# A two-layer transformer pair on eight cores: the input stage with bias from the host and attention units among the projection tiles

## The diff under test

The host lays out the position bias with the masks, ready to add (for query rows 0-127, for rows 128-255, and for the compressed keys), and the one-hot matmul, the HBM round trip, the flips and the masking on GpSimd are gone. The k and v tiles come earlier in the order of weights; the loads at the start are in another order. Attention is cut into six units of 1024 logits a row (two for the first query block, one branch each with all 8 heads; four for the second, each a branch with 2 heads of each group) and one for the compressed keys; their logits, transposes and products stand between or inside the projection tiles. Matmuls of the two groups, which use different halves of the array, alternate. GpSimd forms the remainder of tiles 2, 5, 8, ... from the first on, with nothing between. The gate logits are taken from the unnormed x and scaled in the sigmoid. The 8 output tiles give token-major rows of 512 columns, whose norm uses 16 matmuls with a diagonal to turn back, as the third norm did already. The TensorE issues 12 matmuls on zeros at the start and 4 after the output tiles.

```diff
+MASKS, N_MASKS = layout([("gate_rows", 48), ("near", N_HEADS * P), ("far", N_HEADS * TX), ("blocks", 2 * N_HEADS * N_CMP)])
...
+        "near": placed(pos[:P], pos[:P], pos[:P]),
+        "far": placed(pos[P:], pos, pos),
+        "blocks": np.stack([placed(pos[qt * P:(qt + 1) * P], starts + 31, starts).reshape(P, N_KV, REP, N_CMP) for qt in range(2)], 2).reshape(P, -1),
...
+            gain = slice(0, KEPT["ident"][0])
+            sp.dma_start(kept_sb[:, gain], kept[:, gain]).then_inc(param_loaded, 16)
+            halves = [slice(half * KD // 2, (half + 1) * KD // 2) for half in range(2)]
+            sp.dma_start(hx1[:, halves[0]], x_t[:, halves[0]]).then_inc(x_loaded, 16)
             load_tile(w1_in, 0, 0)
-            gain = slice(KEPT["mix_pre"][0], KEPT["mix_pre"][0] + KD)
-            sp.dma_start(kept_sb[:, gain], kept[:, gain]).then_inc(param_loaded, 16)
-            for half in range(2):
-                chunks = slice(half * KD // 2, (half + 1) * KD // 2)
-                sp.dma_start(hx1[:, chunks], x_t[:, chunks]).then_inc((x_loaded, x_loaded2)[half], 16)
-            before, after = slice(0, gain.start), slice(gain.stop, N_KEPT)
-            sp.dma_start(kept_sb[:, before], kept[:, before]).then_inc(first_loaded, 16)
+            sp.dma_start(hx1[:, halves[1]], x_t[:, halves[1]]).then_inc(x_loaded2, 16)
+            load_tile(w1_in, 1, 1)
+            load_tile(w1_in, 2, 2)
+            after = slice(gain.stop, N_KEPT)
             sp.dma_start(kept_sb[:, after], kept[:, after]).then_inc(first_loaded, 16)
-            load_tile(w1_in, 1, 1)
+            load_tile(w1_in, 3, 3)
             sp.dma_start(first_sb, first).then_inc(first_loaded, 16)
-            sp.dma_start(oh_tab[0:32, :], rel).then_inc(first_loaded, 16)
-            sp.dma_start(masks_sb, masks).then_inc(first_loaded, 16)
-            for t in range(2, Z1):
+            near = slice(0, MASKS["far"][0])
+            far = slice(near.stop, N_MASKS)
+            for t in range(4, Z1):
                 load_tile(w1_in, t, t)
-                if t >= 6 and t % 2 == 0 and t < 6 + 16:
-                    j = (t - 6) // 2
-                    sp.dma_start(cmp_w[:, j, :], w1_cmp[j]).then_inc(cmp_loaded, 16)
+                if t == 5:
+                    sp.dma_start(masks_sb[:, near], masks[:, near]).then_inc(near_loaded, 16)
+                elif t == 6:
+                    sp.dma_start(masks_sb[:, far], masks[:, far]).then_inc(far_loaded, 16)
+                elif 8 <= t < 16:
+                    sp.dma_start(cmp_w[:, t - 8, :], w1_cmp[t - 8]).then_inc(cmp_loaded, 16)
             for t in range(KD):
...
-            pool.wait_ge(pool_filled, NEG_ROW)
-            split_low(pool, 2, None, (2,))
-            pool.wait_ge(brow_ready, 1)
-            pool.dma_start(bias_rows, brow[0:N_HEADS, :]).then_inc(bias_moved, 16)
-            pool.wait_ge(bias_moved, BROW_STORED)
-            rows = bias_rows.tensor
-            pool.dma_start(bias_up, bass.AP(tensor=rows, offset=0, ap=[[1, P], [512, N_HEADS], [1, 3 * P]])).then_inc(bias_moved, 16)
...
-            pool_splits(3, 22)
-            pool.wait_ge(bias_ready, 6)
-            pool.wait_ge(first_loaded, 80)
-            by_all = lambda v, n: v.unsqueeze(1).to_broadcast([P, N_HEADS, n])
-            pool.tensor_tensor(bias_near, bias_t[:, :, P:2 * P], by_all(maskv("keys")[:, 0:P], P), ALU.add).then_inc(key_masked, 1)
-            for qt in range(2):
-                c0 = 159 - qt * P
-                pool.tensor_tensor(bias_cmp[:, :, qt, :], bias_t[:, :, c0:c0 + 16 * N_CMP - 15:16], by_all(maskv("cmp_keys"), N_CMP),
-                                   ALU.add).then_inc(key_masked, 1)
-            pool.wait_ge(key_masked, 3)
-            pool.tensor_tensor(bias_t[:, :, 0:TX], bias_t[:, :, 0:TX], by_all(maskv("keys"), TX), ALU.add).then_inc(key_masked, 1)
-            pool_splits(22, B_FFN + RAW_UP)
+            pool_splits(2, B_FFN + RAW_UP)
...
+            def keep_busy():
+                for bank in POST_BANKS[1]:
+                    pe.matmul(psum[:, bank, :], zeros[:], kept_sb[:, 0:512], start=True, stop=True)
...
+            def in1(k, a=0, b=KD):
+                slot = (B_IN1 + k) % RING
+                if a == 0:
+                    tile_split(pe, B_IN1 + k)
+                    if k >= BODY:
+                        pe.wait_ge(in1_ready, in1_free(k))
+                for c in range(a, b):
+                    if k == 0:
+                        pe.wait_ge(x_split, 4 * X_RAW0 + c // 2 + 1)
+                    for n, (w, x) in enumerate(((w_hi, x_hi), (w_hi, x_lo), (w_lo, x_hi))):
+                        mm = pe.matmul(psum[:, in1_bank(k), 0:TX], w[:, slot, c * P:(c + 1) * P], x[:, c, 0:TX],
+                                       start=(c == 0 and n == 0), stop=(c == KD - 1 and n == 2))
+                if b == KD:
+                    mm.then_inc(tiles_used, 1)
...
-            def bias_flip(n):
-                if n == 0:
-                    pe.wait_ge(bias_moved, BIAS_LOADED)
-                    pe.wait_ge(brow_ready, 1)
-                elif n == 1:
-                    pe.wait_ge(gates_ready, 1)
-                else:
-                    pe.wait_ge(bias_ready, n - 1)
-                pe.matmul(psum[:, BIAS_BANKS[n], :], const("flip"), bias_up.rearrange("p h k -> p (h k)")[:, n * 512:(n + 1) * 512],
-                          start=True, stop=True).then_inc(bias_turned, 1)
-
...
+            def logits(u):
+                qt, b, pair = UNITS[u]
+                nk = P * (qt + 1)
+                if u == 0:
+                    pe.wait_ge(in1_ready, ZKS + 1)
+                else:
+                    pe.wait_ge(logits_read, u)
+                    if u == 1:
+                        pe.wait_ge(in1_ready, ZKW + 1)
+                    elif u == 5:
+                        pe.wait_ge(cmp_hid_ready, 2)
+                for n in range(REP // (qt + 1)):
+                    i = 2 * pair + n
+                    for g in range(N_KV):
+                        half = slice(g * HD, (g + 1) * HD)
+                        mm = pe.matmul(psum[:, g, n * nk:(n + 1) * nk], z1[half, ZQ + i, qt * P:(qt + 1) * P],
+                                       z1[half, (ZKS, ZKW)[b], 0:nk], start=True, stop=True)
+                mm.then_inc(logits_sum, 1)
...
+            def turn(u, part):
+                batch = 2 * u + part
+                if batch > 0:
+                    pe.wait_ge(turned_copied, batch)
+                if part == 0:
+                    pe.wait_ge(probs_ready, u + 1)
+                qt = UNITS[u][0]
+                z = unit_z[:, u % 3, :]
+                for n in range(4):
+                    c = (part * 4 + n) * P if qt == 0 else n * TX + part * P
+                    mm = pe.transpose(psum[:, TURN_BANK, n * P:(n + 1) * P], z[:, c:c + P], const("ident"))
+                mm.then_inc(turned, 1)
...
+            def attend(u):
+                qt, b, pair = UNITS[u]
+                pe.wait_ge(turned_copied, 2 * u + 2)
+                if u == 0:
+                    pe.wait_ge(vtok_ready, 1)
+                for kt in range(qt + 1):
+                    for g in range(N_KV):
+                        half = slice(g * HD, (g + 1) * HD)
+                        if qt == 0:
+                            dst, probs = psum[half, HEAD_BANKS[0], :], probs_t[:, u % 2, g * 512:(g + 1) * 512]
+                        else:
+                            dst = psum[half, HEAD_BANKS[1], pair * TX:(pair + 1) * TX]
+                            probs = probs_t[:, u % 2, kt * 512 + g * TX:kt * 512 + (g + 1) * TX]
+                        mm = pe.matmul(dst, v_tok[:, b, kt, half], probs, start=(u in (0, 2) and kt == 0), stop=False, skip_group_check=True)
+                mm.then_inc(attended, 1)
...
+            for _ in range(12):
+                pe.matmul(psum[:, 4, 0:P], zeros[:], zeros[:], start=True, stop=True)
+            in1(0)
+            in1(1)
+            norm_pe(0, TX, SMALL_BANK)
+            for k in range(2, BODY):
                 in1(k)
-            for k in range(BODY, LATE):
-                in1(k)
-                if k == 13:
-                    pe.wait_ge(norm_part, 4)
-                    gate_logits()
-                if 13 <= k < 19:
-                    bias_flip(k - 13)
-                elif 19 <= k < 21:
-                    cmp_first(k - 19)
+            gate_logits()
+            in1(6)
+            logits(0)
+            in1(7)
+            in1(8)
+            value_turn()
+            logits(1)
+            in1(9, 0, 3)
+            turn(0, 0)
+            in1(9, 3, 6)
+            turn(0, 1)
+            in1(9, 6, KD)
+            in1(10)
+            logits(2)
+            attend(0)
+            in1(11, 0, 3)
+            turn(1, 0)
+            in1(11, 3, 6)
+            turn(1, 1)
+            in1(11, 6, KD)
+            in1(12)
+            logits(3)
+            attend(1)
...
+            def out_tile(m):
```

(209 more changed lines are left out.)

713 lines of the change are left out of this document (294 added, 419 removed).

## What the kernel has to compute

```python
h = rms_norm(x, norm_mix_pre[l])
u = h @ w_in[l]                        # 1024 -> 512 q, 6 x 128 k/v, 24 gates, 3 x 512 conv
kc = compress_kv(k_c, pe_k, wk1, wk2)  # 15 compressed keys; values alike
logits_c = einsum(qg, kc) * scale + tab[:, :, t5_bucket(dist_c)]
logits_s = einsum(q_b, ks) * scale + bias_s       # selected blocks (all 256 keys here)
logits_w = einsum(q_b, kw) * scale + tab[:, :, t5_bucket(dist_w)]    # window
o = g[..., 0:1] * o_c + g[..., 1:2] * o_s + g[..., 2:3] * o_w        # gated sum of three softmaxes
o_conv = b_g * causal_dwconv(c_g * x_t, conv_w)
y = jnp.concatenate([o_nsa, o_conv], axis=-1) @ w_out[l]
x = x + rms_norm(y, norm_mix_post[l])
```

## The kernel as it stood

| | |
|---|---|
| time, median of 3 runs | 771.92 us (770.48 to 776.56) |
| profiled execution | 771.19 us, span 769.6 us on its slowest core |
| spans of the eight cores | 755.1 to 769.6 us, granted clock 0.846 to 0.864 |
| PE busy | 589.8 us (77% of the span) |
| DVE busy | 433.1 us (56%) |
| ACT busy | 284.7 us (37%) |
| POOL busy | 160.3 us (21%) |
| DMA queues | 133.82 MB, mean 174 GB/s |

### Its profile

One profiled execution on the slowest core, in us unless ns is written; L12 is line 12 of the kernel. 1 busy time (PEld: TensorE's weight loads), 2 busy tenths in 40 slices (PEclk: granted clock), 3 DMA queues, 4 the chain that ended last, 5 costly groups with the idle time before them and its releaser, 6 DMA issues.

```text
span 769.6 us, 13738 instructions; the slowest of 8 cores (755.1 to 769.6 us)
## 1 busy us (share of the span) xinstructions
PE 589.8 (77%) x5029; PEld 500.2 (65%) x5029; DVE 433.1 (56%) x779; ACT 284.7 (37%) x541; POOL 160.3 (21%) x111
## 2 busy tenths in 40 slices
PE   3889989879888999999997898787895775000355
PEld 3889887529677999999996775775795644000112
DVE  3527497632687777777676868272333313867200
ACT  4323427635455555555556663420230302000000
POOL 0322240002121200000000115260300000687750
PEclk9999988899998999999998999995895759555566
DMA  7878521003225678656562233933506340799994
GB/s 233 211 259 246 165 72 40 0 1 130 90 82 185 210 246 263 204 191 189 175 195 100 78 143 126 330 115 142 191 31 226 150 182 2 231 314 333 327 361 188
DMA packets 34097, 133.82 MB, mean 174 GB/s; under 512 B 3976, under 2 KB 5400, under 8 KB 30448
## 3 DMA queue, kind: packets, MB, share of 16 engines
q1 hardware_dynamic: 24416, 97.80, 38.3%
q0 software_dynamic: 9616, 35.15, 13.9%
HBM read 132.79 MB, written 0.15 MB: 173 GB/s over the span
## 4 chain that ended last, share of the span: by engine, by line
PE 62%; issue 10%; DMA 10%; DVE 9%; POOL 4%; ACT 3%; SPq 1%; DVEq 0%; POOLq 0%; ACTq 0%
PE psum L851 25%; PE psum L893 7%; PE psum L1278 5%; DMA big<-expert_v,big 5%; PE psum L1134 3%; POOL big L822 3%; DMA ring<-w_in 3%; PE psum L1005 2%; PE psum L1355 2%; PE psum L829 2%; PE psum L1054 1%; PE psum L1269 1%; PE psum L865 1%; DMA big<-w_own 1%; PE psum L1344 1%
## 5 line engine op out<-in xcount | busy, mean ns | idle before, releaser
L851 PE MATMUL psum<-x_hi,w_hi 128*128 128x256 f32 (+1 forms) x624 | 186.0, 298 | 28.0 <-DVE x_lo L1709 12.6
L851 PE MATMUL psum<-x_lo,w_hi 128*128 128x256 f32 (+1 forms) x624 | 180.9, 290 | 0.0
L851 PE MATMUL psum<-x_hi,w_lo 128*128 128x256 f32 (+1 forms) x624 | 180.7, 290 | 0.0
L595 DVE TENSOR_TENSOR w_lo<-ring,w_hi 128x1024 fp32r<-128x1024 f32 x93 | 114.7, 1233 | 75.3 <-ACT w_hi L581 74.9
L851 PEld LDWEIGHTS psum<-x_hi,w_hi 128*128 128x128 f32 x624 | 123.1, 197 | 35.7 <-issue 34.7
L581 ACT ACTIVATE w_hi<-ring 128x1024 fp32r<-128x1024 f32 x107 | 113.0, 1057 | 85.4 <-DMA ring<-w_in 28.5
L851 PEld LDWEIGHTS psum<-x_lo,w_hi 128*128 128x128 f32 x624 | 123.1, 197 | 2.3 <-issue 1.4
L851 PEld LDWEIGHTS psum<-x_hi,w_lo 128*128 128x128 f32 x624 | 123.2, 198 | 0.0
L595 POOL TENSOR_TENSOR w_lo<-ring,w_hi 128x1024 fp32r<-128x1024 f32 x14 | 34.3, 2450 | 345.9 <-ACT w_hi L581 345.9
L1578 PE MATMUL psum<-big 128*32 128x256 f32 x256 | 27.5, 572 | 90.0 <-DMA big<-expert_v,big 90.0
L1578 PEld LDWEIGHTS psum<-big 128*32 128x32 f32 x256 | 10.5, 150 | 106.9 <-issue 106.5
(11 more groups left out here) (343 smaller groups left out, 1017.5 us busy)
## 6 DMA issues: line engine op xcount, KB each, us to landing
ring<-w_ffn SPq DMA_DIRECT2D x66, 512.0 KB, 4.6
ring<-w_in SPq DMA_DIRECT2D x33, 512.0 KB, 4.7
own_late<-w_own SPq DMA_DIRECT2D x14, 1024.0 KB, 10.9
big<-w_own SPq DMA_DIRECT2D x13, 1024.0 KB, 7.7
big<-w_cmp SPq DMA_DIRECT2D x8, 512.0 KB, 7.4
ring<-w_out SPq DMA_DIRECT2D x8, 512.0 KB, 4.1
big<-w_rg SPq DMA_DIRECT2D x8, 320.0 KB, 5.6
big<-bias_rows POOLq DMA_DIRECT2D x1, 1536.0 KB, 13.1
```

The lines of the kernel that those rows point to most:

```text
L595: eng.tensor_tensor(w_lo[:, n % RING, :], ring[:, n % RING, :], w_hi[:, n % RING, :].bitcast(F32), ALU.subtract).then_inc(low_ready2 if n ...
L851: mm = pe.matmul(dst, w[:, slot, k * P:(k + 1) * P], x[:, k, t0:t0 + width], start=(n == 0), stop=(n == 3 * len(chunks) - 1))
```

## Forecast, written ahead of the run

TensorE was taken to bound most of the roughly 208 us stage up to the first residual. Savings of 10 + 10 + 6 + 4 less 5 and 2 gave 23 us, hence 749 us, between 733 and 762.

## On the chip

New time over old: 0.967, so faster.

| | before | after |
|---|---|---|
| median, us (lowest to highest, 5 runs each) | 772.36 (770.48 to 776.56) | 747.47 (745.41 to 781.62) |
| ratio after to before | | 0.967, 95% interval 0.963 to 0.972 |
| span of the profiled execution, us | 769.6 | 744.7 |
| PE busy, us | 589.8 | 573.2 |
| DVE busy, us | 433.1 | 421.8 |

What follows compares the result with a forecast made beforehand.

Steps and rivals of the forecast that it cites:

- The bias path: Start of the input stage and between tiles: HBM round trip off GpSimd saves 10 of 15.7 us, flips gone 6.2 us.
- The overlap of the two groups: Attention matmuls: alternating halves may overlap some; half of the products' 11.1 us would be 5, left out of the sum.
- Units among tiles: Attention behind the tiles, 63 us: spreading its units among tiles fills 10.4 us of TensorE idle time, counted as 10.
- new waits: Interleaved stretch: tiles, softmax and copies depend on each other in fixed order on every engine, costing 5 us.
- The clock: Attention's first two parts, at clocks 0.73 and 0.85: full clock would save 8.8 us, half counted, 4.
- The norm: Row norm behind the output tiles: trades its sums for a diagonal turn, 2 us lost.
- The rival: Interleaved stretch: clock 0.73 follows attention into it, 28 us more than forecast, 777 us; slower by over 1% given 0.03.

## Afterwards

### Why the total came out as predicted, and what was wrong in its terms

Forecast were 749 us and 23 us saved in the stage; measured were 747.5 us and 23.0 us. The sum agrees by luck: its terms missed on both sides, and the misses cancel.

**The main causes, measured.** No single one carries the result. With only the host's bias in the old kernel, feed-forward started at 196.6 instead of 207.6 us: 11.0 us. The rebuilt stage with both groups of heads kept on one half of the array reached 191.0 us: 5.6 us for the units among the tiles, the new load order and the row norm together. Alternating the groups' halves brought it to 184.6 us: 6.4 us. That is 23.0 us. Each number holds in this order of steps; taken in another order they may differ. The load order and the row norm were not tried alone.

The same four kernels over the stage. Tiles are the 24 of the input stage, each 24 matmuls; waits are TensorE's.

| mean of the 8 cores, us | before | host's bias alone | rebuilt, one half | after |
|---|---|---|---|---|
| start to the first tile | 10.9 | 10.7 | 12.1 | 12.0 |
| first tile to the first output tile | 160.4 | 150.7 | 140.7 | 134.7 |
| waits in it | 18.8 | 17.2 | 8.8 | 13.8 |
| of these ahead of tile 8 | 5.6 | 4.9 | 0.3 | 0.0 |
| of these from the first logits on | 10.3 | 11.0 | 8.6 | 13.8 |
| granted clock in it | 0.92 | 0.94 | 0.93 | 0.90 |
| output tiles and norm | 36.6 | 35.1 | 38.0 | 37.7 |

**The bias path: forecast 16, measured 11.0 us.** The prediction gave 10 us to the trip of the bias row through HBM and 6 to the flips. The step that failed is the reading of the chain: it took the time of 47.69 us for the start of tile 5. Counted in matmuls it is tile 8; tile 5 started at 34.06 us, after a wait of 2.0 us for GpSimd, and tile 8 after one of 3.4 us. The load of 9.88 us in the chain was mostly covered by matmuls on tiles already there. And the trip did not cause the wait at tile 8: without it, it was still 2.8 us. The stretch from the first tile to tile 8 became 3.7 us shorter on the mean of the cores, only 0.7 of them in waits, with the clock at 1.00 instead of 0.93. Without the flips, whose matmuls were busy for 6.2 us, tiles 8 to 21 took 3.6 us less, at a clock of 0.92 instead of 0.95. The prediction left out the key masks that GpSimd added behind the flips: beside them and a remainder eight convolution steps on VectorE took 9.7 us instead of 3.4, and attention began 1.7 us later. The other 2.2 us lie in attention and the output tiles and were not traced to a cause. (By means the whole step is 11.4 us, by medians 11.0.)

**The overlap of the two groups: left out of the sum, measured 6.4 us.** The prediction kept it "for the good end", with 5 us for the products alone (its 24 records are 12 products, as each matmul leaves two). With both groups on one half, the logits and products of the units took 25.0 us of TensorE, alternating 13.3 us, while one matmul lasted the same (about 400 ns for 256 columns). The Trainium skill, in "TensorE: Matmul & The Clock Gate", section "Packing small matmuls — row/col tiling", states that small matmuls on different row or column groups of the array run concurrently. This trace agrees: 1.9 times for two halves. Of 15 us freed with the compressed part, 6.4 reached the end of the stage; waits grew by 5.0 us in exchange, and the clock fell from 0.93 to 0.90.

**Units among tiles: forecast 10 us of idle time filled, less 5 us of new waits; TensorE's waits did not shrink.** From the first logits to the first output tile it waited 10.3 us before and 13.8 us after, 12.5 of these at the transposes on the slowest core. With the groups on one half it was 8.6 us. So the idle time was filled and then opened again: matmuls that take half the time cover less of the softmax. The waits that did go are those ahead of tile 8, 5.6 us, which stayed when only the bias was changed. What the tiles cover shows against the same units put behind them: the kernel took 782.2 us, and the stage ended 31.7 us later. Matmuls on zeros in the waits won 10.2 us of these back, with the clock at 1.00 instead of 0.60. Against the old arrangement the gain is much smaller: the old four units behind the tiles, with the host's bias, handed over at 196.6 us, the six new ones behind the tiles at 216.3 us, overlap included. That comparison holds other differences too (norm, load order), so it shows only that the new units need the tiles around them.

**The clock: forecast 4 us back, measured none.** On the slowest core the granted clock from tile 8 (before) or 7 (after) to the end of attention was 0.90 in both traces; over all cores and all tiles it fell from 0.92 to 0.90. The slow phases only lie elsewhere. Sixteen records of 128-column logits took 3.75 us at the low clock before, 2.05 us at the full clock on one half, and 1.16 us at the full clock after. Tile 6 took 4.6 us after, where tiles at full clock take 3.0 to 3.1. The Trainium skill, same page, section "HAM oscillation — how this bites in real kernels", describes a clock that falls when TensorE idles between bursts; the trace of the units behind the tiles agrees, at 0.60. Tile 6 in the kernel after is another case: TensorE had no pause there. It ran the narrow matmuls of the gate logits (24 columns) from 34.2 to 38.1 us, went on with the tile, and the clock fell at about 38.6 us.

**The norm: forecast 2 us lost, measured 1.1 us.** Output tiles and norm took 36.6 us before and 37.7 us after on the mean of the cores (35.1 and 36.9 us up to the first matmul of the next norm on the slowest), 4.1 us of them a wait for a weight remainder on VectorE. The loss is small because four matmuls on zeros stand behind the output tiles: without them, and without twelve at the start that changed nothing, this stretch took 39.7 us.

**The rival did not come.** It had the low clock of 0.73 spread over the interleaved stretch, to 777 us. With tiles between the units the clock stayed at 0.90; it was the kernel with the units by themselves that came to 782 us.

### What to carry to other kernels

Two matmuls that each need half the array should be neighbours on different halves: that halved their time here, and less than half of the saving arrived, because shorter matmuls cover less of the softmax beside them. Count the matmuls before you name the tile that a wait stands at, because a late load behind work already in hand costs only the wait at its end; and take the suspect out before you call it the cause of that wait. When the clock moves about, compare a stretch over all cores: on one core the flips seemed to cost nothing, over eight their going won 3.6 us. Before moving a chain of short steps behind or among other work, ask what covers its waits: here the same instructions cost 31.7 us more in the stage by themselves, a third of it by the clock.

### What the runs showed of the hardware

- VectorE operations with two inputs in SBUF can last as long as the GpSimd operation beside them: a 48-element multiplication took 2.34 us with GpSimd's 1024-element subtraction running, 0.20 us without, and eight steps of 255 elements took 9.7 us beside GpSimd's adds and remainder, 3.4 us without. Giving GpSimd's third of the input remainders to VectorE added 8 us of busy time there and ended the stage 3.1 us earlier; the total, 746.0 against 747.5 us, does not separate from the kernel after.
- TensorE's granted clock rose from 0.60 to 1.00 in the attention stretch through matmuls on zeros in its waits, which was worth 10.2 us of the stage though VectorE set the pace. Four such matmuls ahead of a norm went with a clock of 0.95 instead of 0.82 and were worth 2.0 us.
- Work taken from between tiles can come back in part as clock: six flips with 6.2 us of matmuls went, and the tiles between which they had stood took 3.6 us less, at a clock about 0.03 lower.
